# Prompt attention's position bias and causal mask from a table, added on VectorE together with the row maxima

## The chip, the cores and the metric

One core of one Trainium2 chip runs the whole program. The metric is the device time of one execution in microseconds (us), of which each run gives one value. The profile is one execution, taken by the hardware profiler.

## The reference

One inference step of a decoder layer, over a prompt of 256 tokens and 32 sample tokens (8 sequences of 4 new tokens with 256 in their caches). The input projection feeds two mixers: stick-breaking attention with 8 heads, and sparse attention with 8 query heads in 2 key groups, whose three branches (compressed, selected, window) each have their own keys and values. The output projection, a layer norm, a large product-key expert layer and a second layer norm follow. What is changed belongs to the selected and the window branch of the prompt:

```python
s = jnp.einsum('btgrd,bgtsd->bgrts', qg, ksel).astype(jnp.float32) * SCALE
s = s - slopes * dist_s.astype(jnp.float32)
p_s = masked_softmax(s, dist_s >= 0)
...
s = jnp.einsum('btgrd,bsgd->bgrts', qg, wk).astype(jnp.float32) * SCALE
s = s - slopes * dist_w.astype(jnp.float32)
p_w = masked_softmax(s, mask_w)
```

A prompt of 256 tokens has 4 blocks of 64 and 8 may be selected, and the window is 512 long, so both branches see every earlier key: in both a score gets minus slope times distance, keys after the query are masked, and a softmax over the row follows.

## The kernel before

The kernel is written for each engine by hand: each has one stream of instructions in a fixed order, and semaphores tie them together. SyncE issues most transfers, in its own order; GpSimd (POOL) issues those of the caches. The program has three long parts: the input projection (up to about 78 us), the attention and output projection (about 78 to 205 us), and the expert layer (the rest). Products with fp32 weights are made of three products each, of a high and a low part that ScalarE (`w_hi`) and VectorE (`w_lo`, L1590) split off every `ring` tile of weights.

The part in question is a loop of eight units, u = 0 to 7. A unit is a pair of query heads (r = u // 2, one head of each key group g) and a branch (u % 2). Scores of a unit lie in two PSUM banks, 384 columns each: columns 0 to 127 are the first 128 queries against the first 128 keys, 128 to 383 the other queries against all keys. The steps of a unit:

- `np_scores(u)`, TensorE: for each group a product of the head's slope (on a diagonal) with the table of distances and mask, `dist`, both bf16, into the bank (L846), then the four products of queries and keys added to it (L849). It starts when the bank is free: for units 0 and 1 by `np_free`, later when the exponentials of unit u - 2 are done (`np_e`).
- `np_max(u)`, VectorE: two reductions (L1764, L1765) over both banks give the negated maxima in `sm`.
- `np_exp(u)`, ScalarE: four exponentials (L1323) from PSUM to `pb` with the negated maximum as bias, each with its sum.
- `np_scale(u)`, VectorE: one over the sum (L1771), times the gate (L1772), then four multiplications of `pb` (L1777).
- `np_turn(u)`, TensorE: transposes of `pb` (L861); `np_copy(u)`, ScalarE: their copy to `ptb`; `np_values(u)`, TensorE: products with the values (L882); `np_out`, VectorE: the copy to `oT`.

Around them, in the same orders, run the parts of the sample tokens. TensorE turns the samples' attention (`ns_turn`, L924 to L928) when all exponentials are done (`np_e` at 8), between the transposes of units 6 and 7. Then come `ns_values`, half of three tiles of the output projection (`out_tile`, L640 to L642) and the second sum of squares, `rms_sums(1)` (L952), which waits for `squares_added(1)` on VectorE. That stands in VectorE's order behind the low part of `w_out` tile 2.

SyncE's order in this stretch: the two stores of `kv_out` (78 us), a wait for `ss_tri` (TensorE's sums L912 to L916 of the samples' stick-breaking part, issued behind `np_scores(0)` and `np_scores(1)`), three tiles of `w_out`, eight transfers of 1 MB each that clear a table in HBM (L449), a wait for `ss_pv`, and the other `w_out` tiles with number 2 as the first. `ss_qk` is raised when the samples' scores on the keys `ks` are done (L773); `ks` is not read after that. GpSimd issues the samples' values `vs` and a copy of the window rows to an output in the same stretch. The constants `con` (the distance and slope tables among them) come as one transfer during the input projection.

Of the kernel before, what the change touches and what calls it, by code (L numbers as in the profile page):

```python
# [17 lines left out]
BF16 = mybir.dt.bfloat16  # L18
I32 = mybir.dt.int32
U32 = mybir.dt.uint32  # L20
ALU = mybir.AluOpType
ACT = mybir.ActivationFunctionType
AX = mybir.AxisListType.X

D = 1024
KD = D // 128
# [4 lines left out]
T = TP + NB * TS  # L31
# [4 lines left out]
PAGES = NB * 2  # L36
# [18 lines left out]
SLOPES = [2.0 ** (-(h + 1)) for h in range(8)]  # L55
# [4 lines left out]
def packed(a):  # L60

    bits = np.ascontiguousarray(a.astype(np.float32)).view(np.uint32)
    return ((bits + 0x7fff + (bits >> 16 & 1)) >> 16).astype(np.uint16).view(np.float32)


def constants():
    c = {}
    s = np.arange(128)[:, None]
    t = np.arange(128)[None, :]
    c["ident"] = (s == t) * 1.0  # L70
    c["negtri"] = (s >= t) * -1.0
    c["negones"] = -np.ones((128, 128))
    c["ones"] = np.ones((128, 128))
    c["block"] = np.where(s < t, 0.0, -BIG)
    q, k = s, t
    dist = lambda q, k: np.where(k <= q, -(q - k) * 1.0, -BIG)
    kk = np.arange(256)[None, :]
    c["dist"] = packed(np.concatenate([dist(q, k), dist(q + 128, kk)], 1))
    c["slopes"] = packed(np.concatenate([c["ident"] * slope for slope in SLOPES], 1))
    cpos = np.arange(NC_) * 16 + 31  # L80
    bias = np.zeros((128, 8, 2, NC_))
    mask = np.zeros((128, 2, NC_))
    for tt in range(2):
        qp = np.arange(128)[:, None] + 128 * tt
        mask[:, tt] = cpos[None, :] <= qp
        for h in range(8):
            bias[:, h, tt] = np.where(cpos[None, :] <= qp, -SLOPES[h] * (qp - cpos[None, :]), -BIG)
    c["cbias"] = bias.reshape(128, -1)
    c["cmask"] = mask.reshape(128, -1)

    R = np.arange(128)
    rh, rt = (R % 32) // 4, R % 4
    tab = np.zeros((128, 2, PAST + 32))
    slope = np.array(SLOPES)[rh][:, None]
    for w in range(2):
        b = w * 4 + R // 32
        tab[:, w, :PAST] = -slope * (PAST + rt[:, None] - np.arange(PAST)[None, :])
        nb, nt = np.arange(32) // 4, np.arange(32) % 4
        ok = (nb[None, :] == b[:, None]) & (nt[None, :] <= rt[:, None])
        tab[:, w, PAST:] = np.where(ok, -slope * (rt[:, None] - nt[None, :]), -BIG)  # L100
    c["stab"] = tab.reshape(128, -1)
    c["sctab"] = -slope * (PAST + rt[:, None] - cpos[None, :])
    c["tokrow"] = ((R // 32 * 4 + rt)[:, None] == np.arange(16)[None, :]) * 1.0
    c["rowhead"] = (rh[:, None] == np.arange(8)[None, :]) * 1.0
    sel = np.zeros((128, 2, 128))
    for w in range(2):
        sel[(w * 4 + R // 32) * 4 + rt, w, R] = 1.0
    c["selrow"] = sel.reshape(128, -1)

    col = np.arange(256)  # L110
    cb, ct = col // 32, col % 4
    r = np.arange(32)
    ok = (r[:, None] // 4 == cb[None, :]) & (r[:, None] % 4 < ct[None, :])
    c["blockn"] = np.concatenate([np.where(ok, 0.0, -BIG), np.zeros((96, 256))])
    c["eps"] = np.full((128, 1), EPS)
    c["iota"] = np.broadcast_to(t * 1.0, (128, 128))
    off = np.array(ROWOFF, float)
    c["rowoff"] = np.broadcast_to(off, (128, 16))
    c["rowlen"] = np.broadcast_to(np.concatenate([[0.0], np.diff(off)]), (128, 16))
    c["fold"] = (s % 32 == np.arange(32)[None, :]) * 1.0  # L120
    order, at, parts = {}, 0, []
    last = ["ident", "ones", "iota", "rowoff", "rowlen", "fold"]
    for name, a in sorted(c.items(), key=lambda x: x[0] not in last):
        order[name] = (at, a.shape[1])
        parts.append(a.astype(np.float32))
        at += a.shape[1]
    return order, np.ascontiguousarray(np.concatenate(parts, 1))


CONST, CONST_ARRAY = constants()  # L130
NCONST = CONST_ARRAY.shape[1]
NLIVE = sum(CONST[n][1] for n in ("ident", "ones", "iota", "rowoff", "rowlen", "fold"))


def trunk(nc, xT, w_in, w_gate, w_out, w_q, keysT, uT, v, u_rows, w1, pe_cmp, w2, vecs, ln2_rows, cache_sb, cache_nsa,
          cache_cmp, win_kv, win_rows, page_table, consts,
          y_out, kv_out, win_out):
    ctx = ExitStack()
    with ctx:
# [4 lines left out]
        def at(name, shape, where, dt=F32):  # L144

            return nc.alloc_sbuf_tensor_at(name, [shape[0]] + list(shape[1:]), dt, offset=base + 4 * where)

        def bump(words):
            placed[0] += (words + 15) // 16 * 16
            return placed[0] - (words + 15) // 16 * 16  # L150
# [5 lines left out]
            return n  # L156


        at_con = bump(max(NCONST, NLIVE + KD * T))
        con = at("con", [128, NCONST], at_con)  # L160
        vec = at("vec", [128, 5, KD], bump(5 * KD))
        pt = at("pt", [1, PAGES], bump(PAGES), I32)
# [8 lines left out]
        sact = at("sact", [128, SLOTS], bump(SLOTS))  # L171
        sgate = at("sgate", [128, SLOTS], bump(SLOTS))
        spread_out = at("spread_out", [128, 128], bump(128))
        assert NLIVE + KD * T + 128 <= NCONST
        spread_at = at("spread_at", [128, 128], at_con + NLIVE + KD * T, U32)
        token = at("token", [128, 1], bump(1))
        end = nc.sbuf_usable_end if isinstance(nc.sbuf_usable_end, int) else nc.sbuf_usable_end()
# [5 lines left out]
        o = at_a  # L183
# [3 lines left out]
        vs = [at("vs0", [128, NB, 512], o + PAGES * 768), None]  # L187
        sqb = at("sqb", [128, KD, T], o)
        picked = at("picked", [128, 2, 512], o + KD * T)

        x_hi = at("x_hi", [128, KD, T], o, F32R)
        x_lo = at("x_lo", [128, KD, T], o + KD * T, F32R)
# [62 lines left out]
        sm = at("sm", [128, 160], at_w1 + 3872)  # L255
        pb = at("pb", [128, 4, 2, 384], at_w1)
# [83 lines left out]
        ps = ctx.enter_context(nc.psum_tensor("ps", [128, 8, 512], F32))  # L340

        def k(name, rows=128):
            a, n = CONST[name]
            return con[0:rows, a:a + n]

        def sem(name):
            return ctx.enter_context(nc.semaphore(name))

        con_in, small_in, pt_in, cmp_in, nsk_in, win_in, keys_in = map(
            sem, ("con_in", "small_in", "pt_in", "cmp_in", "nsk_in", "win_in", "keys_in"))  # L350
# [75 lines left out]
        def _(sp):  # L426
# [14 lines left out]
            sp.wait_ge(z_sb, 4 + N_IN)  # L441
            sp.dma_start(kv_out[:, 0:8, :], zT[:, KA:KA + 8, :]).then_inc(out_kv, 16)
            sp.dma_start(kv_out[:, 8:14, :], zT[:, CK:CK + 6, :]).then_inc(out_kv, 16)
            sp.wait_ge(ss_tri, 1)
            for n in (0, 1, 3):
                load(AT_OUT + n, w_out[n])
# [68 lines left out]
            for tt in range(2):  # L515
                for half in range(2):
                    x = slice(half * 512, (half + 1) * 512)
# [110 lines left out]
        def _(pe):  # L628
            mm = nc.tensor.matmul
# [202 lines left out]
            ins.then_inc(nc_qk, 1)  # L832


            alibi, dist = k("slopes").bitcast(BF16), k("dist").bitcast(BF16)
            halves_ = [slice(g * HD, (g + 1) * HD) for g in range(2)]

            def np_scores(u):
                r, br, b = u // 2, u % 2, 2 * (u % 2)
                if u < 2:  # L840
                    pe.wait_ge(np_free, u + 1)
                else:
                    pe.wait_ge(np_e, u - 1)
                for g in range(2):
                    h = 4 * g + r
                    mm(ps[:, b + g, 0:384], alibi[:, h * 128:(h + 1) * 128], dist, start=True, stop=False)  # L846
                for x, keys_, q0 in ((slice(0, 128), slice(0, 128), 0), (slice(128, 384), slice(0, 256), 128)):
                    for g in range(2):
                        ins = mm(ps[:, b + g, x], zT[halves_[g], QB + r, q0:q0 + 128], zT[halves_[g], (SK, WK)[br], keys_],  # L849
                                 start=False, stop=q0 == 128)  # L850
                ins.then_inc(np_qk, 1)

            def np_turn(u):
# [341 lines left out]
        def _(act):  # L1195
# [122 lines left out]
            def np_exp(u):  # L1318
                act.wait_ge(np_s, u + 1)
                for g in range(2):  # L1320
                    for tt, c in enumerate((slice(0, 128), slice(128, 384))):
                        y = (u % 2) * 16 + 2 * g + tt
                        ins = A(pb[:, u % 4, g, c], ps[:, 2 * (u % 2) + g, c], ACT.Exp, bias=sm[:, y:y + 1],  # L1323
                                accum_out=sm[:, y + 4:y + 5])
                ins.then_inc(np_e, 1)

# [249 lines left out]
        def _(dve):  # L1576
# [183 lines left out]
            def np_max(u):  # L1760
                dve.wait_ge(np_qk, u + 1)
                x, b = (u % 2) * 16, 2 * (u % 2)
                m = sm[:, x:x + 4].rearrange("p (g w) -> p g w", w=2)
                V.tensor_reduce(m[:, :, 0:1], ps[:, b:b + 2, 0:128], AX, ALU.max, negate=True)  # L1764
                V.tensor_reduce(m[:, :, 1:2], ps[:, b:b + 2, 128:384], AX, ALU.max, negate=True).then_inc(np_s, 1)  # L1765

            def np_scale(u):
                r, br, x = u // 2, u % 2, (u % 2) * 16
# [15 lines left out]
            def ns_scale():  # L1784
# [10 lines left out]
                    ins = V.tensor_scalar(ssc[:, w, :], ssc[:, w, :], sm[:, 84 + w:85 + w], None, ALU.mult)  # L1795
                ins.then_inc(ns_p, 1)

            np_max(0)
            np_max(1)
            nc_scale()  # L1800
# [475 lines left out]
def lay_out(x_prompt, x_sample, cache_sb_kv, cache_nsa_kv, cache_win_kv, page_table, w_in, cmp_pe, cmp_w1,  # L2276
# [6 lines left out]
    def tiles(w):  # L2283
# [5 lines left out]
    w = np_(w_in)[0]  # L2289
# [36 lines left out]
        "ln2_rows": f(np.broadcast_to(np.stack([np_(ln2_g)[0], np_(ln2_b)[0]])[None], (128, 2, D))), "cache_sb": f(cache_sb), "cache_nsa": f(cache_nsa), "cache_cmp": f(cache_cmp),  # L2326
        "win_kv": f(np.concatenate([win_kT, win_v], 2)),
        "win_rows": f(win.reshape(NB, PAST, 256)), "page_table": f(np_(page_table).reshape(1, PAGES)),
        "consts": CONST_ARRAY,
    }  # L2330


# [28 lines left out]
```

## Time and profile before

| | us |
|---|---|
| device time, median of three runs | 1022.57 |
| the three runs | 1021.15, 1022.57, 1023.81 |
| device time of the profiled execution | 1021.76 |
| span of its instructions | 1020.0 |
| TensorE busy | 1008.5 (99%) |
| VectorE busy | 819.3 (80%) |
| ScalarE busy | 546.2 (54%) |

The span reaches from the first to the last recorded instruction; what is left to the device time lies around it. Busy is time with an instruction at work; TensorE's 99% is an average over stages, and its matmuls' ends are modelled. Times of rows count from the span's start. A start taken from one row and the next gives what an operation holds its engine for; the length of a row is a little more, as neighbours overlap.

### The profile page before, as it was taken

To read this page: it belongs to the slowest core of one execution; us is meant where nothing else is said; L and a number is where in the kernel's file an instruction comes from. 1 tells how busy PE (TensorE), PEld (TensorE's weight loads), DVE (VectorE), ACT (ScalarE), POOL (GpSimd) and SP (SyncE) were. 2 spreads that over 40 slices of the span, in tenths; PEclk is the share of its full clock that TensorE was granted. 3 is DMA by queue.
4 is the path that set the end of the run, shared out by engine and by line. 5 is a ranking of instruction groups with operands and counts; after the bars stand their busy time and mean duration, and the time that the engine had idled before them with its cause. 6 is when DMAs were issued, how large, how long until landed. Compare 5 with 4: busy or idle time off the path is not lost.

```text
span 1020.0 us, 21636 instructions
## 1 busy us (share of the span) xinstructions
PE 1008.5 (99%) x6665; PEld 895.9 (88%) x6665; DVE 819.3 (80%) x1819; ACT 546.2 (54%) x1036; POOL 373.4 (37%) x291
## 2 busy tenths in 40 slices
PE   9999999999999999999999999999999999999997
PEld 7997747999999999998888999988888888888876
DVE  5344377777889988879997599988888889999888
ACT  5436476454545444445556555555555555555553
POOL 0244500000078888888887885011111111111000
PEclk9999999999999999999999999999999999999999
DMA  8656889344588899999899856778889899888763
GB/s 293 257 214 230 306 274 318 121 156 133 189 213 227 227 312 325 308 333 280 270 281 288 231 134 187 256 230 288 302 307 311 299 320 327 301 308 302 260 218 127
DMA packets 123857, 261.77 MB, mean 257 GB/s; under 512 B 29168, under 2 KB 70144, under 8 KB 122496
## 3 DMA queue, kind: packets, MB, share of 16 engines
q1 hardware_dynamic: 89280, 198.31, 56.8%
q0 software_dynamic: 34240, 62.30, 22.2%
q10 hardware_dynamic: 288, 0.59, 0.2%
q8 instruction: 21, 0.34, 0.1%
q14 instruction: 28, 0.23, 0.1%
HBM read 236.83 MB, written 26.38 MB: 258 GB/s over the span
## 4 chain that ended last, share of the span: by engine, by line
PE 92%; SPq 3%; DVE 2%; DMA 1%; ACT 1%; issue 0%; DVEq 0%; ACTq 0%
PE ps L640 12%; PE ps L641 12%; PE ps L642 12%; PE ps L1154 11%; PE ps L1156 11%; PE ps L1155 11%; PE ps L1098 7%; PE ps L1100 4%; SPq L449 3%; PE ps L1131 3%; PE ps L728 2%; DVE w_lo L1590 1%; PE ps L1024 1%; DMA ring<-in_w_out_dram 1%; DMA ring<-in_w_in_dram 0%; PE ps L1044 0%
## 5 line engine op out<-in xcount | busy, mean ns | idle before, releaser
L1590 DVE TENSOR_TENSOR w_lo<-ring,w_hi 128x512 fp32r<-128x512 f32 (+1 forms) x440 | 386.5, 883 | 113.3 <-ACT w_hi L1211 95.5
L1211 ACT CAST w_hi<-ring 128x512 fp32r<-128x512 f32 (+1 forms) x437 | 338.1, 774 | 76.4 <-PE ps L1156 53.1
L577 POOL DMA_INDIRECT gates<-spread_out,spread_at x128 | 241.6, 1888 | 129.4 <-DVE spread_out L2043 82.4
L640 PE MATMUL ps<-h_both,w_hi 128*128 128x256 f32 (+1 forms) x808 | 234.2, 290 | 0.3 <-issue 0.3
L641 PE MATMUL ps<-h_both,w_hi 128*128 128x256 f32 (+1 forms) x808 | 230.2, 285 | 0.0
L642 PE MATMUL ps<-h_both,w_lo 128*128 128x256 f32 (+1 forms) x808 | 228.9, 283 | 0.0
L1154 PE MATMUL ps<-w_hi,y_hi 128*128 128x512 f32 x496 | 193.2, 390 | 0.0
L1155 PE MATMUL ps<-w_hi,y_lo 128*128 128x512 f32 x496 | 193.0, 389 | 0.0
L1156 PE MATMUL ps<-w_lo,y_hi 128*128 128x512 f32 x496 | 193.0, 389 | 0.0
L640 PEld LDWEIGHTS ps<-h_both,w_hi 128*128 128x128 f32 x808 | 153.6, 190 | 1.3 <-issue 1.3
L641 PEld LDWEIGHTS ps<-h_both,w_hi 128*128 128x128 f32 x808 | 153.1, 190 | 0.0
L642 PEld LDWEIGHTS ps<-h_both,w_lo 128*128 128x128 f32 x808 | 151.8, 188 | 0.0
L603 POOL DMA_INDIRECT vrow<-in_v_dram,expert x32 | 36.1, 1127 | 207.7 <-DVE sacc L2153 189.3
L1098 PE MATMUL ps<-h_both,w_hi 128*128 128x512 f32 x320 | 111.5, 392 | 0.0
L1154 PEld LDWEIGHTS ps<-w_hi,y_hi 128*128 128x128 f32 x496 | 93.1, 188 | 20.2 <-DVE y_lo L2128 0.8
L1155 PEld LDWEIGHTS ps<-w_hi,y_lo 128*128 128x128 f32 x496 | 93.1, 188 | 19.4
L1156 PEld LDWEIGHTS ps<-w_lo,y_hi 128*128 128x128 f32 x496 | 93.1, 188 | 19.3
L1463 ACT ACTIVATE u_out<-ps 128x256 f32<-128x256 f32 x96 | 37.0, 386 | 123.4 <-PE ps L642 93.4
L1100 PE MATMUL ps<-h_both,w_lo 128*128 128x256 f32 x320 | 89.9, 281 | 0.0
L1534 ACT CAST y_hi<-a_in 128x256 fp32r<-128x256 f32 x92 | 37.5, 408 | 67.0 <-PE ps L1156 67.0
L1098 PEld LDWEIGHTS ps<-h_both,w_hi 128*128 128x128 f32 x320 | 60.0, 188 | 13.4
L1100 PEld LDWEIGHTS ps<-h_both,w_lo 128*128 128x128 f32 x320 | 60.4, 189 | 0.0
(393 smaller groups left out, 1489.3 us busy)
## 6 DMA issues: line engine op xcount, KB each, us to landing
ring<-in_uT_dram SPq DMA_DIRECT2D x128, 512.0 KB, 4.5
ring<-in_v_dram SPq DMA_DIRECT2D x128, 512.0 KB, 4.6
activations<-u_out SPq DMA_DIRECT2D x96, 128.0 KB
a_in<-activations SPq DMA_DIRECT2D x96, 128.0 KB, 4.3
ring<-in_w_in_dram SPq DMA_DIRECT2D x21, 512.0 KB, 5.0
gates<-spread_out SPq DMA_DIRECT2D x8, 1024.0 KB, 9.1
ring<-in_w_q_dram SPq DMA_DIRECT2D x16, 512.0 KB, 3.3
ks<-in_cache_sb_dram POOLq DMA_DIRECT2D x16, 256.0 KB, 3.2
```

What stands on the lines that cost most here:

```text
L577: nc.gpsimd.indirect_dma_start(g_dram, bass.IndirectOffsetOnAxis(ap=spread_at[:, m:m + 1], axis=0), spread_out[:, m:m + 1], None, compute_ ...
L640: mm(out, hi, hi_, start=start, stop=False)
L641: mm(out, hi, lo_, start=False, stop=False)
L642: return mm(out, lo, hi_, start=False, stop=stop)
L1098: mm(ps[:, bank, :].rearrange("p (a t) -> p a t", a=2), w_hi[slot][:, block_], h_both[:, :, kd * T:kd * T + DT], start=kd == 0, stop=False)
L1100: ins = mm(ps[:, bank, DT:2 * DT], w_lo[slot][:, block_], h_hi[:, kd, 0:DT], start=False, stop=kd == KD - 1)
L1154: mm(out, hi, w_hi[slot][:, x], start=False, stop=False, skip_group_check=True)
L1155: mm(out, lo, w_hi[slot][:, x], start=False, stop=False, skip_group_check=True)
L1156: return mm(out, hi, w_lo[slot][:, x], start=False, stop=stop, skip_group_check=True)
L1211: nc.scalar.copy(w_hi[slot][:, x], ring[:, ring_slot, x]).then_inc(part_hi, 2 if half is None else 1)
L1534: nc.scalar.copy(y_hi[:, r % 2, :], a).then_inc(y_h, 1)
L1590: V.tensor_tensor(w_lo[slot][:, x], ring[:, ring_slot, x], w_hi[slot][:, x].bitcast(F32), ALU.subtract).then_inc(part_lo[ring_slot], 2 if ...
```

## The change

The two products with `slopes` and `dist` go. A table `alibi` with slope times distance and mask for all 8 heads (128 rows of 8 x 384 bf16, which is 1,536 words a row) becomes an input of its own. SyncE loads it to `bias_bits`, over the last pages of `ks`, when `ss_qk` is raised, ahead of its wait for `ss_tri`. `dist` and `slopes` (704 words a row) leave the constants. VectorE waits for the table ahead of `np_max(0)`. `np_max` becomes four `tensor_tensor_reduce`: each writes minus (score + table) to `pb` and the minimum of it, which is minus the row's maximum, to `sm`. The exponentials read `pb` instead of PSUM, with scale -1. `np_scores(u)` from unit 2 on waits for the maxima of unit u - 2 (`np_s`) instead of its exponentials (`np_e`).

```diff
@@ -441,6 +441,8 @@
             sp.dma_start(kv_out[:, 8:14, :], zT[:, CK:CK + 6, :]).then_inc(out_kv, 16)
+            sp.wait_ge(ss_qk, 1)
+            sp.dma_start(bias_bits[:, :], alibi).then_inc(con_in, 16)
             sp.wait_ge(ss_tri, 1)
             for n in (0, 1, 3):
                 load(AT_OUT + n, w_out[n])
@@ -840,14 +841,11 @@
                 if u < 2:
                     pe.wait_ge(np_free, u + 1)
                 else:
-                    pe.wait_ge(np_e, u - 1)
-                for g in range(2):
-                    h = 4 * g + r
-                    mm(ps[:, b + g, 0:384], alibi[:, h * 128:(h + 1) * 128], dist, start=True, stop=False)
+                    pe.wait_ge(np_s, u - 1)
                 for x, keys_, q0 in ((slice(0, 128), slice(0, 128), 0), (slice(128, 384), slice(0, 256), 128)):
                     for g in range(2):
                         ins = mm(ps[:, b + g, x], zT[halves_[g], QB + r, q0:q0 + 128], zT[halves_[g], (SK, WK)[br], keys_],
-                                 start=False, stop=q0 == 128)
+                                 start=True, stop=True)
                 ins.then_inc(np_qk, 1)
@@ -1320,7 +1318,7 @@
-                        ins = A(pb[:, u % 4, g, c], ps[:, 2 * (u % 2) + g, c], ACT.Exp, bias=sm[:, y:y + 1],
+                        ins = A(pb[:, u % 4, g, c], pb[:, u % 4, g, c], ACT.Exp, bias=sm[:, y:y + 1], scale=-1.0,
                                 accum_out=sm[:, y + 4:y + 5])
@@ -1760,9 +1758,13 @@
             def np_max(u):
                 dve.wait_ge(np_qk, u + 1)
                 x, b = (u % 2) * 16, 2 * (u % 2)
-                m = sm[:, x:x + 4].rearrange("p (g w) -> p g w", w=2)
-                V.tensor_reduce(m[:, :, 0:1], ps[:, b:b + 2, 0:128], AX, ALU.max, negate=True)
-                V.tensor_reduce(m[:, :, 1:2], ps[:, b:b + 2, 128:384], AX, ALU.max, negate=True).then_inc(np_s, 1)
+                for g in range(2):
+                    h = 4 * g + u // 2
+                    for tt, c in enumerate((slice(0, 128), slice(128, 384))):
+                        y = x + 2 * g + tt
+                        ins = V.tensor_tensor_reduce(pb[:, u % 4, g, c], ps[:, b + g, c], bias[:, h, c], -1.0, 3.0e38,
+                                                     ALU.add, ALU.min, sm[:, y:y + 1])
+                ins.then_inc(np_s, 1)
@@ -1795,6 +1797,8 @@
+            dve.wait_ge(con_in, 32)
+            bias = bias_bits[:, :].bitcast(BF16).rearrange("p (h c) -> p h c", h=8)
             np_max(0)
             np_max(1)
             nc_scale()
```

The rest of the diff builds the table on the host, passes it in, and moves the places that depend on the size of the constants.

## Rows read from the trace of the kernel before

**Rows 1.** The page: busy time of each engine, and the chain's share by engine.

```profile
PE 1008.5 (99%) x6665; PEld 895.9 (88%) x6665; DVE 819.3 (80%) x1819; ACT 546.2 (54%) x1036; POOL 373.4 (37%) x291
PE 92%; SPq 3%; DVE 2%; DMA 1%; ACT 1%; issue 0%; DVEq 0%; ACTq 0%
```

**Rows 2.** The chain that ended last, 112 to 182 us: start, us, what.

```profile
114.36 1.01 PE ps L773 x8
...
130.59 0.56 PE ps L916 x2
...
164.99 7.27 DMA ring<-in_w_out_dram
```

**Rows 3.** TensorE's timeline: start, us, line, operation, count, idle time before and its releaser.

```profile
139.01 0.50 PE L846 MATMUL ps<-con 128*128 128x384 bf16 x2
139.44 0.93 PE L849 MATMUL ps<-zT 64*128 64x128 f32 x8
...
159.71 0.44 PE L924 MATMUL ps<-con,spb 128*128 128x128 f32 x2
...
175.94 0.75 PE L952 MATMUL ps<-sqb,con 128*128 128x288 f32 x2 [1.75 <-DVE sqb L1813]
```

**Rows 4.** Waits, 110 to 182 us: who for whom, total us, times, longest.

```profile
PEld ps L861 <- DVE pb L1777: 0.9, 2, 0.5
```

**Rows 5.** VectorE's timeline, 105 to 182 us.

```profile
126.81 0.42 DVE L1764 TENSOR_REDUCE sm<-ps 128x2 f32<-128x256 f32 x1
...
137.39 0.18 DVE L1771 RECIPROCAL sm<-sm 128x4 f32<-128x4 f32 x1 [1.79 <-ACT pb L1323]
...
138.73 0.42 DVE L1764 TENSOR_REDUCE sm<-ps 128x2 f32<-128x256 f32 x1
139.06 0.69 DVE L1765 TENSOR_REDUCE sm<-ps 128x2 f32<-128x512 f32 x1
...
141.53 0.18 DVE L1771 RECIPROCAL sm<-sm 128x4 f32<-128x4 f32 x1 [0.31 <-ACT pb L1323]
...
154.90 0.17 DVE L1771 RECIPROCAL sm<-sm 128x4 f32<-128x4 f32 x1
```

**Rows 6.** ScalarE's timeline, 112 to 182 us.

```profile
139.78 0.37 ACT L1323 ACTIVATE pb<-ps,sm 128x128 f32<-128x128 f32 x1 [1.73 <-DVE sm L1765]
...
140.14 0.47 ACT L1323 ACTIVATE pb<-ps,sm 128x256 f32<-128x256 f32 x1
...
145.52 0.54 ACT L1346 ACTIVATE spb<-spb,sm 128x288 f32<-128x288 f32 x1
...
158.79 0.21 ACT L1323 ACTIVATION_READ_ACCUMULATOR pb<-ps,sm 128x1 f32 x1
```

**Rows 7.** VectorE's timeline at 373 us, and two groups: busy us, mean ns of one.

```profile
373.67 1.22 DVE L1616 CUSTOM_DVE_ANT_0 urow<-urow,hrow 128x1024 f32<-128x1024 f32 x1
374.81 0.08 DVE L1616 DVE_READ_ACCUMULATOR2_ANT sact<- 128x1 f32 x1
374.81 1.22 DVE L1590 TENSOR_TENSOR w_lo<-ring,w_hi 128x1024 fp32r<-128x1024 f32 x1
...
L2141 DVE TENSOR_TENSOR a_in<-a_in,gates 128x256 f32<-128x256 f32 x96 | 40.1, 418 | 1.3 <-DMA a_in<-activations 1.3
...
L1602 DVE TENSOR_TENSOR ps<-ps,u_half 128x256 f32<-128x256 f32 x40 | 17.1, 429 | 2.9 <-ACT u_half L1458 2.6
```

**Rows 8.** Stretches: length, busy PE, PEld, DVE, ACT, POOL, clock, DMA share, GB/s.

```profile
115.00:121.00 6.00, 6.00 (x69) 4.04 (x69) 2.02 (x4) 3.61 (x7) 3.34 (x9) 1.00 0.99 364
121.00:127.00 6.00, 6.00 (x103) 4.88 (x102) 4.06 (x10) 2.61 (x9) 2.98 (x6) 1.00 0.78 249
127.00:131.00 4.00, 4.00 (x20) 2.00 (x18) 3.56 (x11) 3.38 (x17) 1.81 (x4) 1.00 0.81 261
131.00:147.00 16.00, 15.88 (x125) 8.23 (x128) 12.70 (x44) 10.28 (x40) 0.00 (x0) 1.00 0.75 258
```

**Rows 9.** DMA issues, 76 to 215 us: KB, us to landing.

```profile
winkv<-in_win_kv_dram POOLq DMA_DIRECT2D x1, 2048.0 KB, 8.3
```

## What the change will do to the time, predicted before it was run

> **What bounds the kernel now.** I read the page first. TensorE is busy for 99% of the span and the chain that ended last lies on it for 92% [rows 1]. Its 3% on SyncE's queue is time in which no engine computes for it, so the chain is read there next: it is all in the stretch that is changed. It leaves TensorE when the last suffix-sum product L916 ends (130.59 + 0.56 = 131.15 us, which raises `ss_tri`), runs along SyncE's queue, where eight 1 MB clearing transfers of L449 stand ahead of the `w_out` loads, to the `w_out` tile that is issued at 164.99 and lands 7.27 us later, and then over ScalarE's and VectorE's halves of that tile [rows 2]. TensorE's timeline shows the same from its side: it waits 1.75 us (its own work ended at 174.19) and starts L952, the second sum of squares, at 175.94 [rows 3]. So before 175.94 two things race: the transfers, which win by 1.75 us, and the attention loop on TensorE, VectorE and ScalarE (units u = 0 to 7).
>
> The loop is itself a race. TensorE's work seems unbroken from unit 1 on, and the two bias products L846 cost 0.43 us of each unit (139.01 to 139.44) [rows 3]. But VectorE and ScalarE form a ring of their own: `np_scale(u)`, then `np_max(u+1)`, then the four exponentials of that unit, then `np_scale(u+1)`. VectorE's L1771 starts at 137.39 and again at 141.53, a period of 4.14 us [rows 5]. Its pieces are 1.34 us of scaling (137.39 to 138.73), 1.05 us from there to the first exponential at 139.78, and 1.75 us to the next L1771 [rows 5, 6]. At the ring's end TensorE has little to spare: the exponentials of unit 7 end at 158.79 + 0.21 = 159.00 and `ns_turn`, which waits for them, starts at 159.71 [rows 3, 6]. That is 0.71 us of cover. What is taken from TensorE is thus given back as soon as the ring is later by more than that.
>
> **The sum, part by part.**
>
> TensorE: eight units lose 0.43 us each, 3.44 us. Two of them (0.86 us) lie ahead of `ss_tri`, which comes at 130.29 instead of 131.15, since those scores wait only for `np_free`. Scores of units 2 and 3 are followed by transposes that already waited for VectorE's scaling (0.9 us of waits in two places [rows 4]), so nothing of the first four goes further down the loop. The wait of `np_scores` on `np_s` instead of `np_e` frees a bank sooner and decides nothing, as TensorE has other work ahead of it.
>
> VectorE: two reductions give way to four fused operations and their four accumulator reads. Before, the first is 0.42 long and the second starts 0.33 after it; the second is 0.69 long, so with the same overlap it holds the engine for 0.60: 0.93 together [rows 5]. The fused form is in the trace on SBUF data: L1616, 1,024 elements, 1.22 us long; its read and the next operation both start 1.14 after it [rows 7]. Taken with the 0.33 of 256 elements above, an operation holds the engine for about 0.07 us and 1.05 ns an element. So 128 elements take 0.20, 256 take 0.34, and a unit 2 x 0.54 = 1.08 against 0.93: +0.15. The way from the first of them to the exponentials becomes 0.20 + 0.34 + 0.20 + 0.42 + 0.05 = 1.21 against 1.05: +0.16. No row has PSUM with a bf16 table as inputs. The nearest, L1602 with PSUM and L2141 without, differ by 11 ns [rows 7], so I take the plain price. The read is between 0 (L1616) and its own length of 0.08 us each; I take 0.01, by L1616, and keep 0.08 for the range.
>
> The Trainium skill speaks against more operations on PSUM (VectorE: DVE Perf Modes, section "The TRN2 errata"): an fp32 operation from PSUM takes 120 cycles plus its elements, one from SBUF 58. By that a unit's four take (480 + 768)/0.96 = 1.30 us against (240 + 768)/0.96 = 1.05, so +0.25 where the rows give +0.15, and over eight units the ring would be 0.8 us later again than in my sum. The trace does not show that distance: 11 ns between the two rows, not 65.
>
> ScalarE: the exponentials read `pb` in SBUF instead of PSUM. The form with bias pointer and sum on 288 SBUF elements takes 0.54 (L1346); on 128 and 256 from PSUM it takes 0.37 and 0.47, so 288 from PSUM would be 0.50 [rows 6]. That is +0.04 an operation, +0.16 a unit. Bounds: 0, and 0.07 an operation, all that lies between 0.47 and 0.54, which is 0.28 a unit.
>
> The ring: its period grows by 0.16 + 0.16 = 0.32 to 4.46. Unit 2's scaling comes 0.35 later (0.16 + 0.16, and 0.03 because the first two maxima cost 0.30 more and 0.27 of idle time before the second goes away). Units 3, 4 and 5 add 0.32 each. Between units 5 and 6 (VectorE full with `ns_scale`, `np_out`, `ss_picked` until 154.90 [rows 5]) only 0.15 is added, then 0.32 again: unit 7 is 1.78 later, and with 0.01 for each of 32 reads 2.1. Its exponentials end at 161.1, `ns_turn` starts at about 161.1 instead of 159.71 (+1.4), and TensorE, unbroken from there, would reach L952 at 174.19 + 1.4 = 175.6. That is still 0.3 ahead of 175.94. So TensorE's 3.44 us are lost to the ring, and the ring's lateness is covered by the transfers. If that cover were gone it would cost 1.4 us.
>
> The transfers: `ss_tri` 0.86 earlier sends three `w_out` loads and the eight clears 0.86 earlier. Against it stands a new load: the table, 128 x 1,536 words, 0.79 MB, issued on SyncE's queue at `ss_qk` (114.36 + 1.01 = 115.4 [rows 2]). Nothing stands behind it there but the wait for `ss_tri`. At 364 GB/s the table is 2.2 us of all DMA engines. From 115 to 121 they are full with POOL's loads; free are (1 - 0.78) x 6 = 1.3 us up to 127 and (1 - 0.81) x 4 = 0.8 up to 131 [rows 8]: 2.1 us, just what it needs. But POOL's 2 MB copy of the window rows, behind its last loads, can then start up to 0.9 later, and the clears run slowly until that copy is out of the way (258 GB/s from 131 to 147 [rows 8]). Bounds for the `w_out` tile: 0.86 earlier (all of the earlier start, nothing of the table) and 2.2 - 0.9 = 1.3 later (all of the table). I take the middle of the likely: half the gain (-0.4), half the push (+0.4), 0.
>
> The table must be in before the first maxima at 126.81 [rows 5], 11.4 us after its issue. The window cache, 2 MB, landed after 8.3 us on full engines [rows 9], so it is there. `consts` is smaller by 704 words a partition (0.36 MB) at 39 us, in a stretch where TensorE never waited: nothing.
>
> Sum: max(transfers 0, TensorE path -0.3) = 0 on the profiled execution's 1021.76 (its span 1020.0 and 1.76 around it). That execution is 0.8 below the median of the three runs, well inside their own spread of 2.7; a change of 0 put on the median gives 1022.6.
>
> **Rivals.**
> (a) The transfers keep their gain: `w_out` 0.86 earlier, then the loop at -0.3 decides. 1022.3. For it: the engines are only 0.81 busy from 127 to 131. Against: the copy beside the clears.
> (b) The reads cost their full 0.08 us. Then every unit is 0.32 dearer than by the plain price: unit 7 is 1.78 + 8 x 0.32 = 4.3 late, `ns_turn` is 4.3 - 0.7 = +3.6, L952 at 177.8, +1.9: 1024.5. Against: L1616's neighbour starts with the read.
> (c) Slower beyond doubt: the mixed operands (PSUM fp32 and a bf16 table) run at half rate. 768 elements more at 1.05 ns are 0.8 us a unit, 6.4 over eight: L952 at 174.19 + 1.1 + 6.4 = 181.7, +5.8: 1028.4. It decides from 0.08 us a unit on (20 ns an operation) and shows as slower than 0.3% from 0.46 us a unit. Against: PSUM or bf16 alone cost nothing in the rows.
> (d) The table pushes the copy and the clears fully: +1.3, 1023.9. Landing late, at 128.6 say, would add 1.8 to the loop and give +1.5, about the same.
> (e) Faster: the slow stretch of the clears (131 to 147 at 0.75 of the engines [rows 8]) mends itself when `w_out` goes first, worth up to 0.25 x 16 = 4 us; then the loop decides, at -0.3, and only if the ring too is not late does TensorE's own saving show, 4 x 0.43 = 1.7 behind unit 3: with all that L952 at 172.5, -3.5, 1019.1.
>
> **Chances.** Forecast 0.40, (a) 0.17, (b) 0.12, (c) 0.06, (d) 0.18, (e) 0.07. About 0.3% (3.1 us) is what a measurement of this kernel can tell from no change; forecast, (a), (b) and (d) all lie within it. Half of (e) may reach beyond it, (c) does, and I add a little to both sides for shifts of later transfers: faster 0.06, same 0.85, slower 0.09. The range takes in (a), (b), (d), and most of (e) down to 1019.8 (-2.8), and above (b) reaches to 1025.5 for (b) with ScalarE's upper bound (8 x 0.12 = 1.0 more), and 0.3 for the spread of runs.
>
> **What would show it.** Right: `ss_tri` near 130.3; the first fused operation at about 126.8; VectorE's reciprocals of `np_scale` at a period of about 4.5 us; `ns_turn` near 161; a wait on TensorE before L952 that has shrunk from 1.75 to under 1 us. Wrong: fused operations on 256 elements over 0.5 us; first maxima waiting for a DMA; L952 off 175.9 by over 2 us; or a difference that arises after 212 us, which nothing here foresees.

## The result, and the profile after

The kernel with the table took 1023.61 us (median of 20 executions, 1021.12 to 1028.87), the kernel before 1022.11 (20 executions, 1020.27 to 1023.81). The ratio is 1.0019 with an interval of [1.001, 1.0028]; a second measurement gave 1.0019 [1.0006, 1.0033]. So the change costs about 1.9 us. That is inside the predicted range and within 0.3%, but it is real: both intervals leave 1 out.

The profiled execution of the changed kernel does not show it. It is the fastest of its 20: 1021.12 us, span 1019.4, where before has 1021.76 and 1020.0. First the page: busy times, and the chain's share by engine.

```profile
PE 1005.8 (99%) x6649; PEld 895.5 (88%) x6649; DVE 820.4 (80%) x1867; ACT 547.3 (54%) x1036; POOL 372.6 (37%) x291
PE 93%; DVE 4%; ACT 1%; issue 0%; DMA 0%; DVEq 0%; SPq 0%; ACTq 0%
```

SyncE's queue had 3% of the chain [rows 1] and has none now; VectorE has 4% instead of 2%. The chain that ended last shows where it went (start, us, what):

```profile
114.24 1.01 PE ps L775 x8
...
131.22 1.01 DVE pb L1779 x4
...
135.62 1.87 ACT pb L1321 x8
137.93 1.01 DVE pb L1779 x4
...
155.79 0.67 PE ps L877 x2
...
175.53 0.50 PE ps L950 x2
```

The walk through the clearing transfers [rows 2] has given way to the loop itself, VectorE and ScalarE in turn up to about 155 us, then TensorE to the second sum of squares (L950, which was L952; TensorE's own timeline has its start at 175.37). SyncE's own timeline has the transfers (start, us of issuing, what):

```profile
115.28 0.34 SPq L445 DMA_DIRECT2D bias_bits<-in_alibi_dram  x1
129.92 1.29 SPq L431 DMA_DIRECT2D ring<-in_w_out_dram  x3
131.25 32.78 SPq L451 DMA_DIRECT2D gates<-spread_out  x8
164.13 10.59 SPq L431 DMA_DIRECT2D ring<-in_w_out_dram  x5
```

`ss_tri` is raised some 1.2 us earlier, and the `w_out` tile behind the clears is issued at 164.13 instead of 164.99 [rows 2]. VectorE's timeline shows the fused operations and the period of the ring:

```profile
126.61 0.29 DVE L1765 CUSTOM_DVE_ANT_0 pb<-ps,bias_bits 128x128 f32<-128x128 f32 x1
...
137.51 0.18 DVE L1773 RECIPROCAL sm<-sm 128x4 f32<-128x4 f32 x1 [1.93 <-ACT pb L1321]
...
138.85 0.29 DVE L1765 CUSTOM_DVE_ANT_0 pb<-ps,bias_bits 128x128 f32<-128x128 f32 x1
139.06 0.09 DVE L1765 DVE_READ_ACCUMULATOR2_ANT sm<- 128x1 f32 x1
139.06 0.42 DVE L1765 CUSTOM_DVE_ANT_0 pb<-ps,bias_bits 128x256 f32<-128x256 f32 x1
139.41 0.09 DVE L1765 DVE_READ_ACCUMULATOR2_ANT sm<- 128x1 f32 x1
...
141.98 0.18 DVE L1773 RECIPROCAL sm<-sm 128x4 f32<-128x4 f32 x1 [0.45 <-ACT pb L1321]
...
160.62 0.18 DVE L1773 RECIPROCAL sm<-sm 128x4 f32<-128x4 f32 x1 [0.60 <-ACT pb L1321]
```

From 137.51 to 141.98 are 4.47 us where before had 4.14 [rows 5]. Start to start, 128 elements hold VectorE for 0.21 us and 256 for 0.35, and the next operation starts together with the read. Two of ScalarE's exponentials, with the table's sum read from SBUF:

```profile
140.08 0.40 ACT L1321 ACTIVATE pb<-pb,sm 128x128 f32<-128x128 f32 x1 [1.92 <-DVE sm L1765]
...
140.48 0.49 ACT L1321 ACTIVATE pb<-pb,sm 128x256 f32<-128x256 f32 x1
```

They are 0.03 and 0.02 longer than before [rows 6], and the four of a unit start 0.40 and 0.50 us apart where they were 0.36 and 0.45. So far the loop is as the prediction had it. TensorE's timeline in the same stretch has something that it did not have:

```profile
132.28 0.88 PE L859 MATMUL ps<-con,pb 128*128 128x128 f32 x6 [1.54 <-DVE pb L1779]
...
134.62 0.85 PE L859 MATMUL ps<-con,pb 128*128 128x128 f32 x6 [0.38 <-DVE pb L1779]
...
144.99 0.67 PE L877 MATMUL ps<-ptc,cvd 47*128 47x256 f32 x2 [0.66 <-DVE oT L1784]
...
147.38 1.35 PE L847 MATMUL ps<-zT 64*128 64x128 f32 x8
148.66 1.54 PE L859 MATMUL ps<-con,pb 128*128 128x128 f32 x6
...
155.79 0.67 PE L877 MATMUL ps<-ptc,cvd 47*128 47x256 f32 x2 [0.58 <-DVE oT L1784]
...
160.80 0.44 PE L922 MATMUL ps<-con,spb 128*128 128x128 f32 x2
```

The same six transposes L859 take 0.85 us at 134.62 and 1.54 at 148.66. The stretches say why (length, busy PE, PEld, DVE, ACT, POOL, granted clock, DMA share, GB/s):

```profile
127.00:131.00 4.00, 3.74 (x18) 1.72 (x17) 3.82 (x22) 3.29 (x16) 1.58 (x3) 1.00 0.83 300
131.00:147.00 16.00, 13.62 (x112) 7.18 (x112) 12.29 (x57) 10.17 (x36) 0.00 (x0) 1.00 0.80 268
147.00:149.00 2.00, 2.00 (x17) 0.97 (x11) 1.97 (x12) 1.41 (x5) 0.00 (x0) 0.69 1.14 341
149.00:151.00 2.00, 2.00 (x10) 1.48 (x10) 0.11 (x1) 2.00 (x9) 0.00 (x0) 0.50 1.00 301
151.00:153.00 2.00, 2.00 (x24) 0.76 (x20) 1.93 (x13) 2.00 (x7) 0.00 (x0) 0.96 1.15 348
```

TensorE is busy for 13.62 of 16 us where it was busy for 15.88 [rows 8], and after it the granted clock is 0.50 for some microseconds: 1.2 GHz of 2.4. Such a stretch is called a dip below. Every execution, timed or profiled, comes with the mean of its granted clock; of the first measurement's timed executions of the kernel before it is not on record. In all 14 profiles the clock falls at the very end too (0.83 from 1010 to 1020 us in the kernel before, 0.91 in the changed one), and otherwise it is below 1.00 only between 130 and 171 us, in the loop and just behind it. So a mean of 0.998 is that of an execution with no dip in the loop or a short one, and the bound of the table, 0.996, is one more stretch of some 4 us at 0.50. The short dip shown above (mean 0.998) does not count as low by this bound.

| kernel | executions | mean clock 0.996 or less | median of these, us | median of the others, us |
|---|---|---|---|---|
| before, the three later measurements | 99 | 7 | 1025.03 | 1022.0 |
| changed, both measurements | 32 | 24 | 1024.6 | 1022.15 |

In the second measurement, with both kernels on one chip, it is 10 of 12 against 4 of 35. The eight others of the changed kernel take what the others of the kernel before take. The difference lies in how often the clock falls: 24/32 less 7/99 of 2.45 us is 1.7 us of the 1.9. The bound is a choice, and short dips slip under it: at 0.997 or less are 26 of 32 executions (median 1024.4 us, the others 1021.9) and 32 of 99 of the kernel before (1023.75 and 1021.8). The kernel before has the same dips, then, less often and shorter. That the clock is the cause, and not only goes with the time, is for the experiments to show.

### The profile page after: what moved, and what is told of

Read it like the earlier page. It is cut to its first block, busy times and chain, and to the rows that moved or that the text cites. A ratio compares the mean times of both kernels' runs of the same rounds, so it can differ in the third digit from the quotient of the medians.

```text
span 1019.4 us, 21654 instructions
## 1 busy us (share of the span) xinstructions
PE 1005.8 (99%) x6649; PEld 895.5 (88%) x6649; DVE 820.4 (80%) x1867; ACT 547.3 (54%) x1036; POOL 372.6 (37%) x291
## 4 chain that ended last, share of the span: by engine, by line
PE 93%; DVE 4%; ACT 1%; issue 0%; DMA 0%; DVEq 0%; SPq 0%; ACTq 0%
PE ps L642 12%; PE ps L643 12%; PE ps L644 12%; PE ps L1152 11%; PE ps L1154 11%; PE ps L1153 11%; PE ps L1096 7%; PE ps L1098 4%; PE ps L1129 3%; PE ps L730 2%; DVE pb L1765 1%; PE ps L1022 1%; DVE w_lo L1588 1%; ACT pb L1321 1%; DVE pb L1779 1%
## 6 DMA issues: line engine op xcount, KB each, us to landing
gates<-spread_out SPq DMA_DIRECT2D x8, 1024.0 KB, 9.1
```

## The experiments

Three theories were set against each other. T1: the change makes TensorE's work thin and its clock falls. T2: the transfer of the table delays the clears and the `w_out` tile. T3: the later ring itself costs time, and the clock has no part in it. An idle product below is bf16, 128 x 384 like those that went, on operands that stand ready; the next product with `start=True` writes over it.

**TensorE gets its products back, without their use.**

```diff
+                idle_l, idle_r = con[:, a_con:a_con + 64].bitcast(BF16), con[:, a_con:a_con + 192].bitcast(BF16)
+                for g in range(2):
+                    mm(ps[:, b + g, 0:384], idle_l, idle_r, start=True, stop=True)
                 for x, keys_, q0 in ((slice(0, 128), ...
```

> The changed kernel with two idle products of the old shape and type (128x384, bf16) kept in every unit in the place of the bias products; their result is overwritten. Theory 1 (TensorE's waits in the loop let its granted clock fall to the lower level, in some executions for longer than in others): the waits shrink, the mean granted clock goes back to 0.998 in nearly all executions, the spread of times back to some 3 us, and the time to that of the kernel before: L952's successor near 175.9 us, ratio 1.000 within 0.0005. Theory 2 (the table's transfer, or memory traffic it moves, makes some executions slower): the transfer is as in the changed kernel, so the time stays at about 1.0019 of before and the clock says nothing. Theory 3 (the later ring itself costs, through what it delays): stays at 1.001 or more, with the clock at 0.998.

Measured: 1023.02 us, ratio 1.0011 [0.9999, 1.0023]; 2 of 12 executions at 0.996 or less, 6 of 12 at 0.997 or less. The clock is back for most of them by the table's bound. The time is not told from either 1 or 1.0019, and T1's forecast, 1.000 within 0.0005, was missed. In the profiled execution L956 (before's L952) starts without a wait and the next stage at 206.11, where before it was 204.91. Its windows show a dip here too:

```profile
158.00:162.00 4.00, 4.00 (x25) 3.52 (x27) 3.34 (x15) 2.77 (x11) 0.00 (x0) 0.67 1.15 348
```
```profile
177.25 0.65 PE L956 MATMUL ps<-sqb,con 128*128 128x288 f32 x2
```

By windows of 1 us the clock is low from 159.3 to 162.7, some 3.4 us at half speed. By an estimate from these rows that costs 1.7 us, without which L956 would be reached at about 175.5, before the 175.94 at which L952 started. So this profile speaks for T1 and not for a ring that costs by its lateness.

**The same from unit 2 on** (`range(2 if u >= 2 else 0)`), so that `ss_tri` keeps its 0.86 us.

> As the first kernel of this set, but units 0 and 1 have no idle products, so that the sums that raise ss_tri stay 0.86 us early. Theory 1: the clock holds at 0.998 if the waits between 130 and 135 us are short enough; the w_out tile keeps its 0.7 to 0.8 us, and the time is 0.3 to 0.7 us below before (ratio 0.9993 to 0.9997). If those first waits are enough to make the clock fall, it is about 1.001. Theory 2: 1.0019 again. Theory 3: 1.001 or more at clock 0.998.

Measured: 1022.45 us, 1.0002 [0.9991, 1.0014]; 3 of 12 at 0.996 or less; the others' median is 1021.93. This is the whole change, its ring as late as in the changed kernel (4.46 us a unit), with no loss that can be told; the interval still allows 1.4 us. The forecast of 0.9993 to 0.9997 was missed. The transfers did not follow `ss_tri`: TensorE's and SyncE's timelines of the profiled execution say

```profile
177.02 0.75 PE L956 MATMUL ps<-sqb,con 128*128 128x288 f32 x2 [1.15 <-DVE sqb L1823]
```
```profile
166.07 10.57 SPq L431 DMA_DIRECT2D ring<-in_w_out_dram  x5
```

The tile was issued 1.1 us later than before although `ss_tri` came early. Over the kernels of this study it was issued between 163.6 and 166.1 with no order that the change explains. This profile has no dip in the loop (mean 0.998), and yet the next stage starts at 206.00: the transfers alone can move it by as much as a dip.

**The table's transfer alone**, on the kernel before, with VectorE waiting for it.

```diff
+            sp.wait_ge(ss_qk, 1)
+            sp.dma_start(bias_bits[:, :], alibi_in).then_inc(con_in, 16)
             sp.wait_ge(ss_tri, 1)
...
+            dve.wait_ge(con_in, 32)
             np_max(0)
```

> The kernel before with nothing but the table's transfer added at the place where the changed kernel has it, and VectorE's wait for it; nothing reads it. Theory 1: clock 0.998, time within 0.5 us of before (the clears may begin up to 0.9 us later behind the moved copy: ratio 1.000 to 1.0009). Theory 2: 1.0019 with a spread up to 1028.

Measured: 1022.45 us, 1.0002 [0.9991, 1.0012]; none of 12 at 0.996 or less, 3 at 0.997. T2 falls: the tile was issued at 165.18, 0.2 later, and the loss is not there. But its profile has a dip too, and there TensorE had no gap at all:

```profile
157.00:159.00 2.00, 2.00 (x15) 2.00 (x16) 1.61 (x3) 1.69 (x9) 0.00 (x0) 0.72 1.15 348
159.00:161.00 2.00, 2.00 (x11) 1.25 (x11) 1.35 (x6) 1.97 (x5) 0.00 (x0) 0.50 1.15 339
```

A short dip in this loop also occurs with the work of before, then, and TensorE's timeline has no wait between 126 and 176 us. The change makes dips more frequent and longer; it doesn't invent them.

**The bias products alone are left out.** The bias and mask of the selected and window branches are then missing, so this is not the reference's computation.

```diff
-                for g in range(2):
-                    h = 4 * g + r
-                    mm(ps[:, b + g, 0:384], alibi[:, h * 128:(h + 1) * 128], dist, start=True, stop=False)
...
-                                 start=False, stop=q0 == 128)
+                                 start=True, stop=True)
```

> The kernel before without the two bias products of each unit and with nothing in their place: bias and mask of the selected and window branches of the prompt are left out. VectorE and ScalarE have the work of before (period of the ring 4.14 us), and no table is loaded. Theory 1: TensorE now waits some 0.4 us a unit for the unchanged ring, as much as in the changed kernel or a little less; the granted clock falls in some executions, mean clock 0.990 to 0.998, time from 0.9 us below before (where it holds) to some 3 us above. Theory 2 and theory 3: nothing is loaded and the ring is not later, so only the gain is left: clock 0.998, ratio 0.9990 to 0.9993, spread 3 us.

Measured: 1021.46 us, 0.9993 [0.998, 1.0005]; 3 of 12 at 0.996 or less, two of them at 0.994 or less, where no execution of before was in 99. Its ring keeps 4.14 us, and TensorE waits in four places of the loop (1.19, 0.38, 0.77 and 0.55 us). That is 2.89 us against 3.16 in the changed kernel, with 3 of 12 low executions against 24 of 32: the sum of the waits does not tell how often the clock falls. Even with nothing put in their place, taking away 3.44 us of products is worth 0.7 us by the ratio, and its interval holds 0.

**One fused operation a unit: a maximum shared by both groups and both stretches of keys.**

```diff
-                for g in range(2):
-                    ...
+                V.tensor_tensor_reduce(pb[:, u % 4, :, :], ps[:, b:b + 2, 0:384], bias[:, r:r + 5:4, :], -1.0, 3.0e38,
+                                       ALU.add, ALU.min, sm[:, x:x + 1]).then_inc(np_s, 1)
```

> The changed kernel with one fused operation of 2 x 384 elements a unit in the place of four: the two groups and both halves of the queries that lie in one row share one maximum (it cancels in the softmax). The operation holds VectorE for 0.87 us (0.07 + 768 x 1.05 ns) instead of 1.11, and the way from its start to the exponentials is 0.96 to 1.0 us instead of 1.23: the ring's period 4.2 instead of 4.46, ns_turn near 159.5. Theory 3 (the later ring costs): the cost is gone, ratio 0.9992 to 0.9997. Theory 1 (TensorE's granted clock falls where its work has become thin): TensorE has 3.4 us less work than before and waits as much as in the kernel without bias products, so executions with a mean clock of 0.996 or less stay (2 to 5 of 12) and the median is 1.000 or above. The table's transfer was cleared by the run with the transfer alone.

Measured: 1022.0 us, 1.0001 [0.9988, 1.0014]; 5 of 12 at 0.996 or less; the others' median is 1021.73. The period is 4.22 us. No loss can be told here, without any product given back and with 5 of 12 executions still low. Its profiled execution (span 1024.0) has a short dip at 131 to 136 us and one that lasted ten microseconds:

```profile
150.00:156.00 6.00, 4.68 (x38) 2.07 (x36) 5.40 (x22) 6.00 (x20) 0.00 (x0) 0.99 1.15 348
156.00:166.00 10.00, 10.00 (x51) 8.15 (x48) 6.44 (x18) 5.04 (x14) 0.00 (x0) 0.50 1.15 346
```

**The same, written back to PSUM** (output `ps[:, b:b + 2, 0:384]`, the exponentials read it there, and `np_scores` waits for `np_e` again), and with idle products as well.

> As the one with a shared maximum, but the fused operation writes back to its PSUM banks, the exponentials read them from there as in the kernel before (0.04 us less each), and TensorE's scores wait for the exponentials again. Ring's period 4.05 us, under the 4.14 of before; unit 7's scaling 0.3 to 0.6 us ahead of before, and the wait before the second sum of squares is about 1.75 us again, since the transfers decide. Theory 3: ratio 0.9992. Theory 1: the same thin TensorE, 2 to 5 of 12 executions at a clock of 0.996 or less, median within 0.0005 of 1.

> As the one before in this set, with idle bf16 products of the old shape in units 2 to 7, so that TensorE's work from unit 2 on is that of the kernel before, the ring is faster than before, and ss_tri is 0.86 us early. Theory 1: clock as in the kernel before (0.997 or more in 11 of 12), ratio 0.9990 to 0.9995, the fastest of all. If the clock does not follow TensorE's work, it is the same as the kernel without the products.

Measured: without idle products 1021.04 us, 0.9992 [0.9981, 1.0003], 2 of 12 at 0.996 or less; with them 1021.64 us, 0.9993 [0.9981, 1.0004], none of 12. The ring is back at 4.14 us in both, where 4.05 had been expected; the 0.08 us that the form in SBUF is longer lie in what this edit changes. Both were run again, and the changed kernel and the first shared form with idle products beside them:

> The changed kernel once more, beside the kernel before and three others on one chip. Theory 1: as in the first 20 executions, 5 to 8 of 12 executions at a mean clock of 0.996 or less, those near 1024.5 us, the others near 1021.8 to 1022.5; ratio 1.001 to 1.003. If the first result was chance, ratio within 0.0005 of 1.

> The kernel with one fused operation and a shared maximum (exponentials read pb in SBUF), with idle products in units 2 to 7. Without them its clock was 0.996 or less in 5 of 12 executions. Theory 1: with them at most 1 of 12, and ratio 0.9990 to 0.9998. If the clock does not follow TensorE's work: 5 of 12 again and 1.0001.

> The kernel with a shared maximum in PSUM and no idle products, once more: ratio 0.9987 to 0.9997, clock 0.996 or less in 1 to 4 of 12 executions.

> The same with idle products in units 2 to 7, once more: ratio 0.9988 to 0.9997, clock 0.997 or more in all executions, spread under 3 us.

Measured: the changed kernel 1024.3 us, 1.0019 [1.0006, 1.0033], 10 of 12 at 0.996 or less, more than the 5 to 8 expected; the shared form in SBUF with products 1021.23, 0.9993 [0.9981, 1.0006], none of 12; the shared form in PSUM without them 1021.72, 0.9991 [0.9978, 1.0004], 5 of 12, and with them 1021.55, 0.9982 [0.9969, 0.9995], 1 of 12, where none had been expected. That last one is the only measurement in this study whose interval lies below 1, and the same kernel's first interval held 1.

The two profiles of the shared form in PSUM without products show what the length of a dip costs in one and the same kernel: with one from 157 to 162 us L950 starts at 175.38 and the next stage at 204.33; with one from 155 to 166 us they start at 178.65 and 207.52, the stage 3.2 us later.

The three pairs that differ in the idle products of units 2 to 7 alone:

| form | without, 0.996 or less | with |
|---|---|---|
| as changed | 24 of 32 | 3 of 12 |
| shared maximum, SBUF | 5 of 12 | 0 of 12 |
| shared maximum, PSUM | 7 of 24 | 1 of 24 |

Only the PSUM pair was measured side by side, twice. The other two compare measurements on different chips.

The profile of the changed kernel taken with the second measurement shows what the first one didn't: an execution with two dips (mean 0.995).

```profile
131.00:135.00 4.00, 2.46 (x14) 2.02 (x14) 3.86 (x18) 1.17 (x5) 0.00 (x0) 0.71 1.02 315
...
160.00:162.00 2.00, 2.00 (x12) 1.44 (x12) 1.34 (x5) 2.00 (x7) 0.00 (x0) 0.50 1.15 348
```
```profile
177.46 0.65 PE L950 MATMUL ps<-sqb,con 128*128 128x288 f32 x2
```

Here L950 comes at 177.46, without a wait and 1.5 us later than before [rows 3], and the next stage at 206.31 instead of 204.91. All the same this was the fastest execution of its 12, 1021.63 us: from there to the end of the span it took 813.6 us where the kernel before took 815.1. Over all profiles that long part took 813.5 to 816.8 us, a spread larger than the loss, so the loss can't be read off the time of one profiled execution. Against these dips stand the same ten microseconds with a shared maximum in PSUM and idle products:

```profile
135.00:156.00 21.00, 21.00 (x167) 10.16 (x166) 15.74 (x57) 17.15 (x62) 0.00 (x0) 1.00 0.89 295
156.00:166.00 10.00, 10.00 (x109) 7.71 (x109) 8.23 (x17) 7.62 (x20) 0.00 (x0) 1.00 1.15 345
```
```profile
175.59 0.75 PE L956 MATMUL ps<-sqb,con 128*128 128x288 f32 x2 [1.76 <-DVE sqb L1820]
```

Busy is 10.00 of 10 here and in the dip of the shared form above, but 109 matmul instructions are done in it against 51. The busy share does not tell a slow TensorE from a loaded one; the clock column and the counts do.

**The ring is held back:** on the changed kernel, a reduction of 512 elements on constants ahead of each unit's fused operations.

```diff
+                V.tensor_reduce(sm[:, 144 + u:145 + u], con[:, 0:512], AX, ALU.max)
                 for g in range(2):
```

> The changed kernel with one more reduction of 512 elements on VectorE (0.60 us) ahead of the fused operations of every unit; nothing uses its result. The ring's period becomes 5.06 us and unit 7 comes 4.8 us later. By the cover of the transfers as the changed kernel's profile shows it (TensorE waited about 1 us at L950), 3.8 us of that show: ratio to before 1.0019 + 0.0037 = 1.0056 if only lateness counts. Theory 1: TensorE waits some 5 us more in the stretch, and the mean clock falls further, to 0.990 to 0.994 in most executions, which adds 1 to 4 us: ratio 1.006 to 1.010.

Measured: 1028.54 us, 1.0067 [1.0048, 1.0087]; all six executions at 0.994 or less. The period is 5.05 us. TensorE's timeline and the stretches:

```profile
133.89 1.54 PE L859 MATMUL ps<-con,pb 128*128 128x128 f32 x6 [2.73 <-DVE pb L1780]
```
```profile
132.00:134.00 2.00, 0.11 (x1) 0.11 (x2) 1.90 (x9) 0.47 (x2) 0.00 (x0) 0.62 0.92 253
134.00:138.00 4.00, 4.00 (x19) 2.98 (x20) 3.71 (x17) 2.08 (x5) 0.00 (x0) 0.50 0.95 274
...
160.00:170.00 10.00, 9.65 (x43) 7.24 (x44) 6.59 (x26) 5.57 (x14) 0.00 (x0) 0.50 1.13 348
```

The clock falls within the wait of 2.73 us, and again within the second of two more waits (1.69 us before 158.20 and 1.30 us before 160.35). Here lateness and clock both cost, and this run doesn't separate them.

What the runs show together: the loss is paid in granted clock (T1). The products given back to TensorE, useless as they are, bring the clock back in all three pairs. In the pair of the change as it is, the time follows, from 1.0019 twice to 1.0002 with the ring as late as in the changed kernel; in the two shared forms the difference in time is within the intervals. T2 fell. T3 as the whole cause fell with the run from unit 2 on and with the eight executions of the changed kernel whose clock held. A shorter ring without products brings the time back as well (1.0001, 0.9992, 0.9991), with 12 of 36 executions still low. How much of that is fewer and shorter dips, and how much a loop that ends earlier and so covers them, isn't separated.

## Why the prediction was right or wrong

The time was right in range and class, 1022.6 forecast and 1023.61 measured. The mechanism that sets the difference was not in it: the forecast was no change, the measured one is 1.9 us, and it fits into the range because that was widened upwards for rivals (b) and (d), neither of which happened. That is luck.

- **TensorE's path.** The forecast was a period of 4.46, `ns_turn` at 161.1 and L952 reached at 175.6. Measured in the profiled execution: 4.46 as a mean over units 2 to 5 (137.51 to 150.89), 160.80, and 175.53 by the chain. The prices behind it held nearly: 0.18 more for VectorE and 0.15 for ScalarE in the unit shown, with 0.16 forecast for each, and nothing for the reads. Rivals (b) and (c) fell with that. Unit 7's scaling came 1.59 late and not 2.1 (160.62 against 159.03), as the 0.3 for the reads did not show and the loop began 0.2 earlier (126.61 against 126.81). `ns_turn` then stood behind TensorE's own work and not behind the exponentials, which ended at 160.58; the last wait on the path was the 0.58 us for `np_out` (L1784).
- **The Trainium skill's distance between PSUM and SBUF** (VectorE: DVE Perf Modes, section "The TRN2 errata") would have put the ring 0.8 us later. The rows of the fused form from PSUM, 0.21 and 0.35 start to start, are those of the plain price; the measurement decides against that figure here.
- **`ss_tri`.** Forecast 130.29; SyncE went on at 129.92, and at 130.24 in the second profile. Right.
- **The transfers, taken as 0.** In the first profiled execution they kept their whole gain, 164.13 against 164.99, which is rival (a): the loop then decides, at 175.53 instead of 175.94. The next stage (L1042) started at 204.24, 0.67 earlier. In the second profile the tile was issued at 164.79. Over other kernels with an early `ss_tri` it came anywhere from 1.2 us earlier to 1.1 later, so half gain, half push was a fair centre for a term that scatters, and no size for one execution. Rival (d) fell with the run of the table alone, (e) was not seen in any run.
- **The step that failed: "TensorE's 3.44 us are lost to the ring", with the waits that arise from it costed at nothing, and "TensorE, unbroken from there".** That a wait on an engine with spare time costs nothing holds only while its clock stays. Here the freed time became waits of 1.54, 0.38, 0.66 and 0.58 us, and 24 of 32 executions had a low mean clock, which the profiles place in the loop, where TensorE then ran at 1.2 GHz. With L952 reached at 175.6 against 175.94, the prediction had itself reduced the cover to 0.3 us; the dip then falls on a path with none. The missing term is 1.9 us over all executions, 2.5 in those with a low clock.
- The sum was right for the eight executions whose clock held: 1022.15 in the changed kernel, 1022.0 before.

The Trainium skill states a rule from which this term could have been drawn (TensorE: Matmul & The Clock Gate, section "Part 1: The HAM clock gate"): the throttled clock is TensorE's default and its activity releases it, with two levels, 1.2 and 2.4 GHz. The rows agree on the levels, 0.50 and 1.00, with values between only in stretches that hold a change. They agree in direction on the cause, by the three pairs; the dip of the table-only kernel, with TensorE busy for all 4 us of it, shows that a busy column alone doesn't tell when it happens.

Open stay: why one execution of a kernel has a dip and the next has none; what in TensorE's work, beyond the waits, decides; whether the best form's gain (0.7 to 1.8 us by its two ratios) is more than the scatter between measurements; and what the 1.0011 of the kept products is made of, as its interval reaches from 0.9999 to 1.0023.

## What to carry to other kernels

Work taken off a TensorE that is nearly always busy is worth nothing while another ring sets the pace, and it can cost more than nothing: price the waits that it leaves by what a dip of the clock would cost (half speed for a few microseconds) and by the cover on that path. Read the mean granted clock of every execution, not one profile; both profiled executions here were the fastest of their sets, and the first showed a gain. If a product must go, shorten the loop with it (here one fused operation with a shared maximum, written back to PSUM), or keep TensorE fed through the thin stretch.

## What the runs showed of the hardware that was not expected

- The granted clock halves within a loop in which TensorE is busy for 13.62 of 16 us, and the same six transposes go from 0.85 to 1.54 us. In the shared form one dip lasted ten microseconds, in which the rows have TensorE busy throughout.
- Two idle bf16 products a unit mostly keep it up: 36 of 68 executions had a mean of 0.996 or less without them, 4 of 48 with them, over the three pairs.
- A fused add and minimum from PSUM with a bf16 table in SBUF costs 0.21 us for 128 and 0.35 for 256 elements a row, and the read of its accumulator nothing.
- The table beside GpSimd's loads: it landed in 9.1 us, and the 2 MB load of the window cache took 10.5 instead of 8.3 us [rows 9]. TensorE's timeline shows no wait for it.

```profile
winkv<-in_win_kv_dram POOLq DMA_DIRECT2D x1, 2048.0 KB, 10.5
bias_bits<-in_alibi_dram SPq DMA_DIRECT2D x1, 768.0 KB, 9.1
```
